# Banded attention units of 64 queries of two heads instead of 128 queries of one

### What does this kernel compute?

```python
def window_gqa(q, k, v, sink, t5_bias):          # 8 query heads, 2 key/value heads
    ...                                          # WB_BLOCK = WB_WINDOW = 128
    kb, vb = band(k), band(v)                    # blocks n-1, n, n+1
    qb = (q * (HEAD_DIM ** -0.5)).reshape(b, nblk, WB_BLOCK, WB_KV_HEADS, g, HEAD_DIM)
    s = jnp.einsum('bnqhgd,bnkhd->bnhgqk', qb, kb).astype(jnp.float32)
    ...
    valid = (np.abs(rel) <= WB_WINDOW)[None] & ((kpos >= 0) & (kpos < l))[:, None, :]
    s = jnp.where(jnp.asarray(valid)[None, :, None, None], s + bias[None, None], NEG)
    p = jax.nn.softmax(jnp.concatenate([s, sink_b], axis=-1), axis=-1)[..., :-1].astype(v.dtype)
    o = jnp.einsum('bnhgqk,bnkhd->bnqhgd', p, vb)
```

### What does the change do?

Window units take the form of the neighbourhood units. A unit is now 64 queries of both heads of a pair: `q` is loaded block-diagonally (a DMA for each head with 256-byte pieces, instead of one DMA), and the score operand is 128x128 against all 128 partitions of `kT`, which held the shared keys twice already. The values are loaded twice, side by side in `v_w` (two DMAs with 256-byte pieces instead of one), so the stationary operand of `weigh` is 128x128 too, and each matmul writes 128 partitions: of its output, rows of head h and columns of head h's queries are kept. Units, key blocks and passes are as many as before (28 with nk = 3 and 8 with nk = 2 in a pair), in the order of tokens. `mix` of a window group is two 64x256 operations (9 groups in a pair) in place of one 64x512 (or 64x256) per head and group (10 in a pair). The tables are indexed by the half of the 128-query tile (`e`) with both heads down the partitions; `mask_window` is [128, 2, 384] in place of [128, 384], and is still loaded for pair 0. The bias loads are four of 64 partitions in place of two of 128, the sinks two in place of one. A window pair is stored once, and the last pair in two pieces, 7 bands and then 2 (128 partitions x 512 tokens).

```diff
-        "mask_window": wb,
+        "mask_window": np.concatenate([wb.transpose(1, 0, 2)] * 2),
...
 def local_units():
...
+    for pair in range(PAIRS):
+        for at in range(NB):
+            for slot in range(4):
+                if pair < PAIRS // 2:
+                    window, (lo, hi), shift = False, band_keys[at], 0
+                else:
+                    _, lo, nk, shift = tile_keys[2 * at + slot // 2]
+                    window, hi = True, lo + nk
+                out.append(LocalUnit(pair, window, at, slot, lo, hi - lo, shift, pair * NB + at, slot == 3))
...
+        v_w = [x[:, 0:2].rearrange("p c b d -> p (c b) d") for x in v]
...
-        mask_window = sb("mask_window", [P, 3 * P])
+        mask_window = sb("mask_window", [P, 2, 3 * P])
...
+                src = m.na_q[pair] if pair < 4 else m.wb_q[pair - 4]
+                for h in range(2):
+                    rows = slice(h * HD, (h + 1) * HD)
+                    sp.dma_start(q[pp][rows, :, h], src[rows].rearrange("p (u x) -> p u x", x=HD)).then_inc(qk_in[pp], 16)
...
-                    sp.dma_start(q[pp][:, 0:TOK // P].rearrange("p u h x -> p (u h x)"), m.wb_q[pair - 4]).then_inc(qk_in[pp], 16)
                     for h in range(2):
-                        sp.dma_start(kT[pp][h * HD:(h + 1) * HD], m.wb_k[kv]).then_inc(qk_in[pp], 16)
...
+                        sp.dma_start(kT[pp][rows], m.wb_k[kv]).then_inc(qk_in[pp], 16)
+                        for e in range(2):
+                            off = (((pair - 4) * 2 + h) * P + e * HD) * WB_PITCH + WB_LEFT
+                            sp.dma_start(raw_w[pp][rows, e], dram_ap(m.wb_skew, off, [[WB_PITCH, HD], [1, 3 * P]]))\
+                              .then_inc(bias_in[pp], 16)
...
-                    sp.dma_start(v[pp][:, 0].rearrange("p b d -> p (b d)").rearrange("p (t d) -> p t d", d=HD), m.wb_v[kv])\
-                      .then_inc(vg_in[pp], 16)
+                    for h in range(2):
+                        sp.dma_start(v_w[pp][:, :, h * HD:(h + 1) * HD], m.wb_v[kv]).then_inc(vg_in[pp], 16)
...
+                cuts = [0, NB] if pair < PAIRS - 1 else [0, NB - 2, NB]
+                for lo, hi in zip(cuts, cuts[1:]):
+                    sp.wait_ge(mixed_done, mixed_to[groups_[hi - 1]])
+                    sp.dma_start(m.mixT[pair, :, lo * BAND:hi * BAND], mixed[pair % PB][:, lo * BAND:hi * BAND])\
+                      .then_inc(stored[pair % PB], 16)
...
+                lhsT = q[pp][:, 4 * u.at + u.slot].rearrange("p h x -> p (h x)")
                 if u.window:
-                    rows = slice(u.h * HD, (u.h + 1) * HD)
-                    lhsT, rhs = q[pp][rows, u.at].rearrange("p h x -> p (h x)"), kT[pp][rows, u.k0 * P:u.k0 * P + n]
+                    rhs = kT[pp][:, u.k0 * P:u.k0 * P + n]
...
-                    if u.window:
-                        c = ((u.k0 + j) * HD) % P
-                        lhsT, dst = v[pp][:, 0, (u.k0 + j) // 2, c:c + HD], out_ps[u.group % 2][u.h * HD:(u.h + 1) * HD]
...
+                    lhsT = v_w[pp][:, u.k0 + j] if u.window else v[pp][:, u.slot, u.k0 + j]
...
+                for h in range(2):
+                    rows, cols = slice(h * HD, (h + 1) * HD), slice(u.at * BAND, (u.at + 1) * BAND)
+                    if u.window:
+                        view = lambda x: x[rows, cols].rearrange("p (s x) -> p s x", s=4)
+                        picked = src[rows, :].rearrange("p (s h x) -> p s h x", s=4, h=2)[:, :, h]
```

More of the change, by code:

```diff
@@ L87, in shape_constants @@
     rel = np.arange(384)[None, :] - 128 - np.arange(P)[:, None]
-    wb = np.where(np.abs(rel) <= 128, 0.0, -NEG)
+    wb = np.where(np.abs(rel) <= 128, 0.0, -NEG).reshape(2, HD, 3 * P)
     onehot = (t5_bucket(np.arange(RELS) - 255)[None, :] == np.arange(32)[:, None])
@@ L115, in window_units @@
     return out
-LocalUnit = namedtuple("LocalUnit", "pair window h at cb k0 nk shift group slot closes")
+LocalUnit = namedtuple("LocalUnit", "pair window at slot k0 nk shift group closes")
 def local_units():
[L123 to L134, removed]
+    out, band_keys = [], []
+    for rb in range(NB):
+        band_keys.append((max(rb - 1, 0), min(rb + 2, NB_S)) if rb < NB_S else (NB_S, NB))
+    tile_keys = window_units()
+    for pair in range(PAIRS):
[7 more added lines that the diff above has]
+                out.append(LocalUnit(pair, window, at, slot, lo, hi - lo, shift, pair * NB + at, slot == 3))
     return out
@@ L585, in local_stage @@
     groups_of = [[u.group for u in UNITS if u.pair == pair] for pair in range(PAIRS)]
-    window_of = {u.group: u.window for u in UNITS}
-    mixed_to = np.cumsum([1 if window_of[g] else 2 for g in range(len(window_of))]).tolist()
+    mixed_to = [2 * (g + 1) for g in range(UNITS[-1].group + 1)]
     first_of = {}
@@ L618, in local_stage @@
         block = ctx.enter_context(nc.Block())
-        VG = lambda pair: 16 * (17 if pair < 4 else 2)
-        BIAS = lambda pair: 16 * (24 if pair < 4 else 3)
+        VG = lambda pair: 16 * (17 if pair < 4 else 3)
+        QK = lambda pair: 16 * (3 if pair < 4 else 4)
+        BIAS = lambda pair: 16 * (24 if pair < 4 else 6)
         so_far = lambda size, pair: sum(size(p) for p in range(pair % PB, pair + 1, PB))
         MASKS = 16 * 3
-        STORES = lambda pair: 16 * (1 if pair < 4 else 2)
+        STORES = lambda pair: 16 * (1 if pair < PAIRS - 1 else 2)
         TABLES = np.cumsum([2] * 4 + [8] * 4).tolist()
@@ L702, in _ @@
                 else:
-                    for h in range(2):
+                    for e in range(2):
                         for table, c in ((full, 0), (head, P)):
                             pool.wait_ge(table_done, made)
-                            nc.gpsimd.tensor_tensor(table[pp][:, h, KEY0:W - c], mask_window[:, c:3 * P], raw_w[pp][:, h, c:3 * P],
+                            nc.gpsimd.tensor_tensor(table[pp][:, e, KEY0:W - c], mask_window[:, e, c:3 * P], raw_w[pp][:, e, c:3 * P],
                                                     ALU.subtract).then_inc(table_done, 1)
                             pool.wait_ge(table_done, made + 1)
-                            nc.gpsimd.tensor_tensor(table[pp][:, h, KEY0 - 1:KEY0], zero[:], sink[pp][:, h:h + 1], ALU.subtract)\
+                            nc.gpsimd.tensor_tensor(table[pp][:, e, KEY0 - 1:KEY0], zero[:], sink[pp][:], ALU.subtract)\
                               .then_inc(table_done, 1)
@@ L718, in score @@
                 if i == first_of[u.pair]:
-                    pe.wait_ge(qk_in[pp], 48 * (u.pair // PB + 1))
+                    pe.wait_ge(qk_in[pp], so_far(QK, u.pair))
                     if i == 0:
@@ L798, in bias @@
                 if u.window:
-                    table = head[pp][:, u.h, cols] if u.shift else full[pp][:, u.h, cols]
-                    into, scores = biased[:, i % 3, cols], score_ps[i % SB][:, cols]
+                    table = (head if u.shift else full)[pp][:, u.slot % 2, cols]
                 else:
                     at = 4 if u.at in (0, NB_S) else 0
-                    table = (inner if u.nk == 3 else edge)[pp][:, COL_TABLE[u.cb], at:at + 4 * u.nk]\
+                    table = (inner if u.nk == 3 else edge)[pp][:, COL_TABLE[u.slot], at:at + 4 * u.nk]\
                         .rearrange("p o c -> p (o c)")
-                    into, scores = biased[:, i % 3, cols], score_ps[i % SB][:, cols]
+                into, scores = biased[:, i % 3, cols], score_ps[i % SB][:, cols]
                 dve.wait_ge(scores_done, i + 1)
@@ L828, in mix @@
                 dve.wait_ge(pv_done, i + 1)
[L829 to L837 removed]
+                for h in range(2):
[3 more added lines that the diff above has]
+                        picked = src[rows, :].rearrange("p (s h x) -> p s h x", s=4, h=2)[:, :, h]
+                    else:
+                        view = lambda x: x[rows, cols].rearrange("p (r b c) -> p r b c", r=4, b=4)
                         picked = src[rows, :].rearrange("p (b h r c) -> p b h r c", b=4, h=2, r=4)[:, :, h]\
                             .rearrange("p b r c -> p r b c")
[L840 removed]
+                    nc.vector.tensor_tensor(view(mixed[pp]), picked, view(gT[pp]), ALU.mult).then_inc(mixed_done, 1)
             for b in range(SB):
```

36 lines of the change are left out of this document (6 added, 30 removed).

### What does the profiler show before the change?

How to read it: one execution, slowest core, us unless ns; L and a number is a source line. 1 busy time by engine, 2 the same in 40 slices (tenths; PEclk the granted TensorE clock), 3 DMA queues, 4 the chain that set the end, 5 groups by cost and what they waited for, 6 DMA issues and landing times. The chain is left out here.

```text
span 4413.2 us, 55399 instructions
## 1 busy us (share of the span) xinstructions
PE 4120.7 (93%) x18296; PEld 2987.3 (68%) x18296; DVE 2569.4 (58%) x4393; ACT 1976.3 (45%) x3184; POOL 970.9 (22%) x520
## 2 busy tenths in 40 slices
PE   4799999969998998898999999999999999999899
PEld 1288888858655783585567677666667766667677
DVE  0633332348655552423677778777778777777444
ACT  0234333346554211232455555555555555555522
POOL 0000000011000000002344344444434444434400
PEclk7899999989999999997899999999999999999999
DMA  8321121177231530111000000000000000000053
GB/s 268 131 82 72 63 81 44 45 153 166 69 98 37 161 110 27 53 53 44 1 13 11 14 13 9 14 9 11 13 14 9 13 10 12 11 13 12 26 162 126
DMA packets 183526, 250.98 MB, mean 57 GB/s; under 512 B 66079, under 2 KB 142047, under 8 KB 176631
## 3 DMA queue, kind: packets, MB, share of 16 engines
q1 hardware_dynamic: 173344, 240.14, 18.3%
q10 hardware_dynamic: 9879, 6.98, 1.1%
HBM read 162.45 MB, written 85.42 MB: 56 GB/s over the span
## 5 line engine op out<-in xcount | busy, mean ns | idle before, releaser
L1563 ACT ACTIVATE ml_p_f<-ml_scores 128x1024 f32<-128x1024 f32 (+1 forms) x528 | 535.2, 1014 | 743.3 <-PE ml_scores L1418 694.1
L1389 POOL TENSOR_TENSOR ml_p_lo<-ml_p_f,ml_p_hi 128x1024 fp32r<-128x1024 f32 x256 | 620.7, 2425 | 835.0 <-ACT ml_p_hi L1564 820.0
L1628 DVE TENSOR_REDUCE ml_peaks<-ml_aux 128x1 f32<-128x512 f32 x1024 | 677.1, 678 | 149.2 <-PE ml_aux L1418 144.4
L1564 ACT ACTIVATE ml_p_hi<-ml_scores 128x1024 fp32r<-128x1024 f32 (+1 forms) x528 | 531.2, 1006 | 0.0
L1665 DVE TENSOR_TENSOR ml_p_lo<-ml_p_f,ml_p_hi 128x1024 fp32r<-128x1024 f32 (+1 forms) x272 | 378.0, 1390 | 175.3 <-ACT ml_p_hi L1564 166.6
L1418 PE MATMUL ml_scores<-ml_q_hi,ml_k_hi 97*128 97x512 f32 (+1 forms) x1056 | 449.9, 426 | 16.7 <-issue 13.9
L1418 PE MATMUL ml_aux<-ml_k_hi,ml_q_hi 96*128 96x512 f32 (+1 forms) x1056 | 443.7, 429 | 22.1 <-DVE ml_peaks L1628 21.7
L1418 PE MATMUL ml_out_ps<-ml_p_hi,ml_v_hi 128*128 128x512 f32 (+1 forms) x1056 | 425.4, 403 | 13.4 <-POOL ml_p_lo L1389 10.4
L545 DVE TENSOR_TENSOR pr_x_lo<-hT,pr_x_hi 128x512 fp32r<-128x512 f32 (+1 forms) x280 | 179.0, 640 | 438.9 <-ACT pr_x_hi L535 438.8
L1418 PE MATMUL ml_out_ps<-ml_p_lo,ml_v_hi 128*128 128x512 f32 (+1 forms) x1056 | 417.9, 396 | 0.0
L1418 PE MATMUL ml_scores<-ml_q_lo,ml_k_hi 97*128 97x512 f32 (+1 forms) x1056 | 416.1, 394 | 0.0
(11 more groups left out here) (161 smaller groups left out, 7248.8 us busy)
## 6 DMA issues: line engine op xcount, KB each, us to landing
mod_w<-in_ada_w SPq DMA_DIRECT2D x12, 2048.0 KB
o_raw<-mixT SPq DMA_DIRECT2D x36, 512.0 KB, 4.8
pr_w_raw<-in_ev_w SPq DMA_DIRECT2D x6, 2048.0 KB, 8.0
lc_v<-na_v_dram SPq DMA_DIRECT2D x64, 144.0 KB, 5.1
x<-o_x SPq DMA_DIRECT2D x18, 512.0 KB, 3.1
o_x<-x SPq DMA_DIRECT2D x18, 512.0 KB, 5.7
x_in<-in_x_sample SPq DMA_DIRECT2D x4, 2048.0 KB, 11.7
o_x<-in_x_sample SPq DMA_DIRECT2D x16, 512.0 KB, 3.4
```

Source lines behind the costliest of these rows:

```text
L1389: nc.gpsimd.tensor_tensor(p_lo[:, n % 3, 0:w], p_f[:, (s * NU + n) % 2, 0:w], p_hi[:, n % 3, 0:w].bitcast(FP32), ALU.subtract).then_inc(lo ...
L1563: nc.scalar.activation(p_f[:, (s * NU + n) % 2, 0:w], src[:, 0:w], ACT.Exp).then_inc(exp_done, 1)
L1564: nc.scalar.activation(p_hi[:, n % 3, 0:w], src[:, 0:w], ACT.Exp).then_inc(exp_done, 1)
L1628: nc.vector.reduce_max(peaks[:, col:col + 1], src[:], AX.X).then_inc(prep_dve, 1)
```

### How long did it take before?

| | us |
|---|---|
| median of 3 runs | 4409.07 (4408.87 to 4411.76) |
| the profiled execution | 4415.06 |
| its span | 4413.2 |
| local_stage, in the span | 884 to 1424 |
| of it the window pairs, from the last store of pair 3 to the last of pair 7 | 1138.0 to 1418.9 |

### What did the forecast say?

PE was taken to bound window pairs, pausing at shape changes. Gains of 65.2 us in the pairs, less 0.7 at the start, plus 1.7 at the end, made 66.2, taken as 66: 4343 us, range 4336 to 4355.

### What happened to the run time?

The edit saved 1.5% of the run time.

The changed kernel takes 4341.51 us (median of 4 runs, 4336.69 to 4344.28) against 4408.97 before (4404.77 to 4411.76): the ratio is 0.9847, 95% interval 0.983 to 0.9864, so 67.5 us faster. The forecast was 4343 us, 66 us faster, with a range of 4336 to 4355.

What follows compares the result with a forecast made beforehand.

Steps and rivals of the forecast that it cites:

- Bound and cause: Window pairs: PE bounds them; a unit with nk = 3 loses 0.47 us to three shape changes, 0.157 us each.
- Pairs 4 to 6: These window pairs fall from 72.02, 71.87 and 71.84 us to 55.5 each, 49.2 us gained.
- the waits: PE waits in a changed window pair: 0.5 us, bounds 0 and 1.1, on top of 55.0 us of work.
- Pair 3's stretch and pair 7: First five window units' scores in pair 3's stretch gain about 1.5 us; pair 7 gains 14.5 after waits and chain.
- Weight loads: Weighted-sum loads grow from 64 to 128 columns, 136 to 192 ns each, hidden behind passes at no cost.
- The first rival: Longer weight loads of window weighted sums paid in full: only 21 us gained, 4388 us; chance 0.03.
- DVE, ACT and POOL: Window pairs: DVE works some 42 us of 55.5, extra mix time hidden; DVE and ACT stay under PE per nk = 3 unit.
- The second rival: The DVE, ACT and POOL chain takes over in window pairs, 3 us lost each: 56 us gained, 4353 us; chance 0.08.
- Loads: Window loads hidden, worst 40 us (queue some 24) against 47; late loads lose above 69 us, 4442 us at 80; chance 0.02.
- Start: Start of the stage: the doubled mask_window, 192 KB more ahead of the gates, costs 0.7 us, bounds 0 and 2.
- End: End of the stage: last mix +0.4 us, smaller last store -2.1 us, net -1.7 us.
- The other stages and the median: Other stages stay as before; span 4347 us, execution 4349; median 4343 by keeping the 6.0 us difference from profiled execution.

Runs made afterwards that it cites:

- The single edits: Changed kernel with each window unit's weighted sum alone narrow (64 of 128 value columns): 4389.3 us; with its scores alone narrow (64 partitions of one head): 4391.9 us.
- the batching: PE takes units two at a time, operand shapes untouched: in the kernel before 4377.2 us, in the changed kernel as control 4344.3 us.
- the 64-column kernel: Changed kernel with values and transposed probabilities in fp32r, window weighted sums using only the first 64 value columns: 4263.4 us; the fp32r control with 128 columns: 4273.9 us.
- the kernel before by twos: Kernel before, operand shapes untouched, but PE takes the units two at a time: 4377.2 us, ratio 0.9929.
- the kernel with the heads side by side: Kernel before, narrow operands kept, units ordered tile then head, PE two at a time so both heads' narrow matmuls are neighbours; single mix and store: 4299.2 us.
- the kernel with the late mask: Changed kernel with the doubled mask_window taken out of the first loads and loaded with pair 2's: 4340.9 us, ratio 0.9843.

### Why was the prediction right?

*Bound and cause.* The reading from two rows of four starts held: window pairs were bound by PE, at the same clock, and 0.47 us of each unit went with three changes of shape. The single edits show that the price belongs to the change, the batching shows it without touching an operand. The Trainium skill, "TensorEngine Tiling (Array Packing)", Key Properties, says that a change of tiling mode drains TensorE. With fp32 operands the runs agree in that each change has its pause, of 0.15 to 0.17 us; with fp32r a 64-column operand had none. That the pause is a drain, and not something else that a change of shape brings, no run separates.

*Pairs 4 to 6.* Forecast 49.2 us, measured 51.2. The term was mis-sized by the waits: I took 0.5 us a pair from the 1.0 us that a neighbourhood pair loses, and there are none (54.86 us measured, 55.0 by the rounded sum). That is 2 us too little gain in the three pairs.

*Pair 3's stretch and pair 7.* 1.5 and 14.5 forecast, 1.8 and 14.3 measured.

*Weight loads.* 192 ns instead of 136, hidden, as the earlier trace rows had it. The first rival is out in fp32. In fp32r, with half the passes, there is something of it: the 64-column kernel is 1.7 us a pair faster than that with 128, and from its weighted sum to the next scores it takes 0.27 us (1170.01 to 1170.28) for 0.37 (1170.33 to 1170.70). That the longer loads are the cause is a reading; no run varies them alone.

*DVE, ACT and POOL.* DVE works 41.5 us a pair (42 forecast) and its waits for scores, 24.1 us in pairs 5 and 6, are for PE. The second rival is out.

*Loads.* SP's queue holds a window load for 23.3 us (1193.48 to 1216.78) to 24.9 us (1138.62 to 1163.53), where the worst case had some 24, and no first score or weighted sum of a window pair waits for one. What would happen at 69 us was not tried.

*Start.* Forecast 0.7 us. The last store of pair 2 comes 2.0 us later in the span (1084.86 to 1086.89), but 1.3 us of it stand ahead of the stage. From the stage's first load it is 200.5 us before and 201.2 after, 0.7 us. That this is just the forecast is luck: among the kernels with the doubled mask in the first loads and fp32 the interval varies from 200.1 to 201.2, and the kernel before by twos, with the small mask, has 200.9.

*End.* Forecast -1.7 us net, measured -2.5 for the store, with the mix inside pair 7's figure.

Sum for the stage: 1.8 + 51.2 + 14.3 - 0.7 + 2.5 = 69.1, against 69.0 measured from its first load to the next stage's first DMA and 66.2 forecast. Pairs and end were forecast 2.9 us too low.

*The other stages and the median.* They were to stay as before, and in the profiled executions they did not: 1.3 us more ahead of the stage, 7.3 us less behind it. So the span came out at 4338.2 us where 4347 was forecast. The median came out near because the profiled execution lay 6.0 us above the median before and 1.5 below it after. That 4343 and 4341.5 us are 1.5 us apart is in part luck; the 95% interval of the ratio is 15 us wide.

What the prediction left aside is the other side of that section of the Trainium skill, that different tiles can load and multiply in parallel; the kernel with the heads side by side agrees, at 42 us less than the changed one. The kernel before was slow not because its operands were narrow, but because each stood between wide ones.

### What carries over to other kernels?

Compare the starts of consecutive groups between a slow and a fast stretch of the same kernel before you look for waits: a pause inside the array shows as busy time. Where narrow fp32 operands alternate with full ones, there are three ways out: put like beside like (4377 us here), fill up to full operands (4341), or put operands of different array halves next to each other (4299); the last needs no zeros and is the best. Sort a suspected cost by where it should move if it is real, one narrow operand, both, and fewer changes, since their sums differ.

### What did the runs show of the hardware that was not expected?

*Concurrent halves.* Two 64*128 score matmuls on different partition halves, or two 128*64 on different column halves, take the time of one: 0.85 us for four passes of 384 columns, 0.81 us for twelve of 128, in both cases the wait for the next group included.

*Order of issue.* With the second head's weighted sum issued wholly behind the first's, overlap falls only in part: 0.27 us more for two units instead of the 0.54 for which strict order with a one-pass seam stood. In the trace the passes fall into two chains that start 0.275 us apart (1231.868 and 1232.143), each with its passes 0.109 us apart or more. So the second head seems to start after three of the first's six passes; the records do not name the head.

*The clock outside the stage.* Of the 7.3 us by which the two profiled executions differ behind the changed stage, 3.4 fall between it and the latent attention (705.5 and 702.1 us, of which the clock records have 128.6 and 121.8 us at half clock), 3.7 into the latent attention and 0.2 behind it. The code is the same in all. Longer runs also tend to have a lower mean clock: of 15 runs of the kernel before on one chip the shortest, 4405.6 us, had 0.966 of full clock, the longest, 4417.4 us, 0.962. From its first scores to its last weighted sum the kernel before took 2042.96 us, the changed one 2039.28, and that with the heads side by side 2056.83:

```profile
2129.35:4172.31 2042.96, 1999.19 (x8331) 1434.13 (x8331) 1544.05 (x1994) 1183.45 (x1403) 896.55 (x453) 0.99 0.05 12
2517.70:2521.10 3.40, 3.40 (x9) 1.97 (x8) 0.00 (x0) 1.13 (x3) 0.00 (x0) 0.50 0.02 5
```

```profile
2058.26:4097.54 2039.28, 1993.21 (x8331) 1429.87 (x8331) 1545.74 (x1994) 1182.60 (x1403) 896.68 (x453) 1.00 0.05 12
```

```profile
1998.96:4055.79 2056.83, 2002.60 (x8331) 1434.37 (x8331) 1543.86 (x1994) 1183.75 (x1403) 896.23 (x453) 0.99 0.05 12
2388.70:2395.40 6.70, 6.70 (x12) 3.02 (x12) 1.38 (x2) 3.49 (x5) 0.00 (x0) 0.50 0.00 1
```

The second row of the first and of the last block is a stretch at half clock (1.2 GHz) near the start of a head. In the last kernel PE stood idle for 2.1 us twice ahead of it:

```profile
2385.55 0.38 PE L1431 MATMUL ml_scores<-ml_q_hi,ml_k_hi 97*128 97x256 f32 x1 [2.12 <-issue]
...
2386.12 0.28 PE L1431 MATMUL ml_scores<-ml_q_lo,ml_k_hi 97*128 97x256 f32 x1
2388.51 0.27 PE L1431 MATMUL ml_scores<-ml_q_hi,ml_k_lo 97*128 97x256 f32 x1 [2.11 <-issue]
2388.62 0.77 PE L1431 MATMUL ml_scores<-ml_q_hi,ml_k_hi 97*128 97x512 f32 x1
2389.20 0.63 PE L1431 MATMUL ml_scores<-ml_q_lo,ml_k_hi 97*128 97x512 f32 x1
...
```

The same passes follow each other every 0.42 us there, 0.23 elsewhere. In all eleven kernels and the two compared, the span of the latent attention is longest, 2056.8 us, where the clock records have most time at half speed (45.0 us), and shortest, 2038.4 us, in the kernel with the late mask, where they have least (12.5 us; 33.3 in the kernel before, 17.4 in the changed one). But the clock is not all of it. In the kernel with the heads side by side six heads begin with two idle stretches of PE of 1.5 to 2.5 us, one behind the other; in the other twelve kernels each of these heads has one, of 2.0 to 2.7 us. In the whole latent attention PE is idle for 57.0 us, against 49.0 in the changed kernel, so 8 of its 17.5 us more are idle time. Where the second stretch comes from is open: the profile shows nothing that PE waited for. A kernel can so lose in a stage that it doesn't touch what it gained in another: with the heads side by side the local stage is 58 us shorter than in the changed kernel, the total 42.
